# VectorE's short convolution of the sample columns, moved six slots behind its chunk

## The edit

The sample convolution leaves the place ahead of the chunk's own taps. VectorE does it for the `OWNS` chunk that ended six slots ago, after the short taps of the current slot and ahead of what else the slot has (long taps, pair work), into an accumulator `accS` of its own. ScalarE's SiLU of the samples moves from slot s + 3 to slot s + 7. Two semaphores order this: `s_cvS` (convolution done: ScalarE waits for it before the SiLU, and before it overwrites `pres` for the next `OWNS` chunk) and `s_silS` (SiLU done: VectorE waits for it before it overwrites `accS`; TensorE and GpSimd wait for its 24th before they use the samples' q, k and v). The count `s_sil` now counts prompt chunks alone.

```diff
+        accS = sb(dl2, [128, 16, 8])
+        s_cvS, s_silS = sem("s_pcvS"), sem("s_psilS")
...
-            return CONVN[c] + sum(1 for d in OWNS if CONVN[d] <= CONVN[c])
+            return CONVN[c]
...
 # ScalarE, slot s + 1, before the copies to pres
                                 if m > 1:
-                                    e.wait_ge(s_cv, CONVN[OWN_AT[m - 1]])
+                                    e.wait_ge(s_cvS, m - 1)
...
+                        for c in P_END.get(prev(b, j, 7), []):
                             if c in OWNS:
-                                e.activation(out=(kTs, vTs, qTs)[x][:, h, :], in_=acc[CONVN[c] % 2][:, 342:470], func=AF.Silu).then_inc(s_sil, 1)
+                                e.wait_ge(s_cvS, OWNS[c])
+                                e.activation(out=(kTs, vTs, qTs)[c[1]][:, c[0] % 8, :], in_=accS[:].rearrange("p s l -> p (s l)"), func=AF.Silu).then_inc(s_silS, 1)
...
 # VectorE
-                            if c in OWNS and qs[0] == 0:
-                                sv = av[:, 342:470].rearrange("p (s l) -> p s l", l=8)
-                                o.inc(e.tensor_scalar(out=sv, in0=pres[:, :, 3:11], scalar1=pv[:, PV_QW + 4 * fc + 3:PV_QW + 4 * fc + 4], scalar2=None, op0=ALU.mult))
-                                for q in range(3):
-                                    o.wait()
-                                    o.inc(e.scalar_tensor_tensor(out=sv, in0=pres[:, :, q:q + 8], scalar=pv[:, PV_QW + 4 * fc + q:PV_QW + 4 * fc + q + 1], in1=sv, op0=ALU.mult, op1=ALU.add))
...
+                        for c in P_END.get(prev(b, j, 6), []):
+                            if c not in OWNS:
+                                continue
+                            m, fc = OWNS[c], 8 * kind_of(c) + c[0] % 8
+                            cw = [pv[:, PV_QW + 4 * fc + q:PV_QW + 4 * fc + q + 1] for q in range(4)]
+                            e.wait_ge(s_pre, m)
+                            if m > 1:
+                                e.wait_ge(s_silS, m - 1)
+                            o.inc(e.tensor_scalar(out=accS[:], in0=pres[:, :, 3:11], scalar1=cw[3], scalar2=None, op0=ALU.mult))
+                            for q in range(3):
+                                o.wait()
+                                ins = e.scalar_tensor_tensor(out=accS[:], in0=pres[:, :, q:q + 8], scalar=cw[q], in1=accS[:], op0=ALU.mult, op1=ALU.add)
+                                if q == 2:
+                                    ins.then_inc(s_cvS, 1)
+                                else:
+                                    o.inc(ins)
...
 # TensorE before the transposes of n = 16; GpSimd before the squares of the samples
-                                e.wait_ge(s_sil, sil((15, 2, 2)))
+                                e.wait_ge(s_silS, 24)
```

## The program it belongs to

```python
qkv_c, qkv_state = causal_dwconv(qkv, qkv_prev, qkv_conv_w)   # width 4, per channel
qkv_c = jax.nn.silu(qkv_c)
q, k, v = jnp.split(qkv_c, 3, axis=-1)
q = l2_normalize(q...) * (DN_HEAD_DIM ** -0.5); k = l2_normalize(k...)
```

## Where the time went without the edit

| what | value |
|---|---|
| median of 3 runs | 1418.68 us (1414.55 to 1432.13) |
| the profiled execution | 1414.04 us, slowest core 5, span 1412.5 us |
| spans of the 8 cores in it | 1398.1 to 1412.5 us |
| busy share of the span | PE 77%, DVE 62%, ACT 41%, POOL 44% |
| first sample convolution, last | 458.5 us, 940.9 us |

### Its profile

The page is one execution under the profiler, slowest core; times in us unless marked ns, Lnnn a source line. Parts: engine busy times, 40 slices in busy tenths (PEclk is TensorE's granted clock), DMA queues, the critical chain, the costliest instruction groups (busy, mean ns, idle before and its releaser), DMA issues. The chain is left out here.

```text
span 1412.5 us, 32777 instructions; the slowest of 8 cores (1398.1 to 1412.5 us)
## 1 busy us (share of the span) xinstructions
PE 1084.7 (77%) x11260; PEld 643.7 (46%) x11260; DVE 873.9 (62%) x1607; ACT 579.2 (41%) x1243; POOL 628.3 (44%) x684
## 2 busy tenths in 40 slices
PE   1577978877887897778788788789875676599994
PEld 0345544544553554444455555455553343244441
DVE  0245478778778948777866767665541354447774
ACT  0345543443443444343444444344333554233332
POOL 2032077677676733636442332415324221336654
PEclk9888996995997999988999999999978788699997
DMA  9951230230131134111212122412458656957762
GB/s 145 162 88 17 53 48 16 39 49 16 31 56 17 32 54 71 31 35 33 36 33 52 32 38 38 73 34 48 70 93 137 109 90 118 206 179 235 244 208 109
DMA packets 53569, 112.16 MB, mean 79 GB/s; under 512 B 21008, under 2 KB 33680, under 8 KB 50448
## 3 DMA queue, kind: packets, MB, share of 16 engines
q0 software_dynamic: 21648, 66.79, 29.2%
q1 hardware_dynamic: 31760, 43.28, 10.0%
HBM read 156.38 MB, written 21.07 MB: 126 GB/s over the span
## 5 line engine op out<-in xcount | busy, mean ns | idle before, releaser
L651 PE MATMUL ps<-t 128*128 128x345 bf16 (+3 forms) x2496 | 502.4, 345 | 89.5 <-DVE t L1094 50.0
L651 PEld LDWEIGHTS ps<-t 128*128 128x128 bf16 x2496 | 234.1, 103 | 238.0 <-issue 102.7
L1094 DVE SCALAR_TENSOR_TENSOR t<-ps,t 128x342 f32<-128x342 f32 (+1 forms) x360 | 204.6, 568 | 80.0 <-ACT t L861 63.0
L1129 DVE SCALAR_TENSOR_TENSOR t<-t 128x1024 f32<-128x1024 f32 x120 | 162.8, 1357 | 4.7
L1559 PE MATMUL ps<-t 128*128 128x512 bf16 x576 | 132.1, 384 | 3.7 <-DVE t L1739 3.7
L869 ACT CAST t<-t 128x128 bf16<-128x128 f32 x128 | 38.1, 298 | 235.6 <-DVE t L1012 235.1
L210 POOL DMA_DIRECT2D t<-w_blk x76 | 46.2, 608 | 198.4 <-PE ps L651 165.4
L1253 POOL TENSOR_TENSOR t<-t 128x342 bf16<-128x342 bf16 (+1 forms) x72 | 58.7, 815 | 146.2 <-ACT t L885 129.9
L866 ACT ACTIVATE t<-ps,t 128x128 bf16<-128x128 f32 x128 | 47.0, 367 | 156.8 <-PE ps L615 156.8
L1273 POOL TENSOR_SCALAR t<-t 128x128 f32<-128x128 f32 x120 | 105.4, 878 | 12.8 <-POOL t L1275 11.1
L1012 DVE SCALAR_TENSOR_TENSOR t<-t,ps 128x128 f32<-128x128 f32 x128 | 44.1, 344 | 95.9 <-PE ps L618 95.0
(11 more groups left out here) (253 smaller groups left out, 2044.4 us busy)
## 6 DMA issues: line engine op xcount, KB each, us to landing
t<-w_blk POOLq DMA_DIRECT2D x76, 512.0 KB, 5.5
t<-xres SPq DMA_DIRECT2D x18, 512.0 KB, 5.4
y<-t SPq DMA_DIRECT2D x9, 1024.0 KB, 3.9
t<-sdelta SPq DMA_DIRECT2D x16, 512.0 KB, 6.5
odelta_s<-t SPq DMA_DIRECT2D x16, 512.0 KB, 4.5
t<-w_out POOLq DMA_DIRECT2D x3, 2048.0 KB, 25.9
t<-xo POOLq DMA_DIRECT2D x2, 2364.0 KB, 67.8
t<-ck POOLq DMA_DIRECT2D x4, 1024.0 KB, 15.3
```

The costliest lines, as they stand in the source:

```text
L651: ins = e.matmul(out=psb[ci % 2][:, 0:n_], lhsT=wt(w)[:, k, :], rhs=m[:, k, c0:c0 + n_], start=k == 0, stop=k == 15)
L1094: ins = e.scalar_tensor_tensor(out=av[:, 0:w], in0=bk[:, q:q + w], scalar=pv[:, PV_QW + 4 * fc + q:PV_QW + 4 * fc + q + 1], in1=av[:, 0:w] ...
L1129: o.inc(e.scalar_tensor_tensor(out=hv, in0=src, scalar=cw, in1=hv, op0=ALU.mult, op1=ALU.add))
```

## On the chip

| | before | after |
|---|---|---|
| median, same session | 1417.04 us (6 runs) | 1402.03 us (6 runs) |
| profiled execution, slowest core's span | 1414.04 us, 1412.5 us | 1401.88 us, 1400.3 us |
| passes 8 to 15, median over the 8 cores | 515.9 us | 504.9 us |

A forecast was written before the change was run, and what follows sets the result against it. No engine was full: TensorE's work plus its waits set the block. Eight blocks x 1.76 = 14.1 us, less 1.6 for passes 8 to 11, gave 12.5; from one profiled execution of 1414.04 us, 1402. Range 1389 to 1420.

The forecast's parts named there:

- Slot 8, the k chunk: TensorE's wait for the k chunk's short taps shrinks by 1.76 us, from 2.57 to 0.81.
- Slot 12, the v chunk and the new wait: ScalarE's copy waits 0.8 us for the single `pres`, plus 0.2 for the SiLU: 1.0 of 1.76 us given back.
- Slot 14: Part of the loss returns as ScalarE's and VectorE's queues are relieved: 0.5 us, bounds 0 and 1.0.
- Slot 20, the q chunk: Copy delayed from 877.9 to 879.3 by the v convolution; VectorE's taps start 1.76 us earlier than before, not 3.1.
- about 0.8 us or goes: Sign of being right: TensorE's waits for line 1094 in slots 8 and 20 shrink to about 0.8 us or vanish.
- The late block: From one start behind a q chunk to the next takes about 58.8 us instead of 60.6.
- Passes 8 to 11: VectorE has less idle time there to hide the convolution: 0.4 us taken off each of four blocks, 1.6 in all.
- The port: GpSimd and VectorE contend for SBUF: 4.8 us less gain if v convolutions meet squares, 3 us more if present meetings vanish.
- Things costed at nothing: Shorter `s_sil` count, later sample use, semaphore waits and SiLU table loads (18 at line 885; bound 31 us) cost nothing.
- The slack of line 1007's reader: VectorE's line 1007 comes 0.2 to 0.3 us late, within its reader's slack, so TensorE does not wait for it.
- rival 1: All is kept, the `pres` wait absorbed: 15 x 1.76 = 26.4 us, time 1388; fewer clock stretches could add 4 us; chance 0.13.
- Rival 3: Slower: single `pres` delays TensorE through ScalarE's queue, 1.0 us in slot 12, up to 1.5 in 18; 1434 or 1424; chance 0.08.

The follow-up runs named there:

- experiment 6: Two `pres` buffers, with the q chunk's convolution alone four slots behind instead of six, against the kernel before: 1385.17 us, ratio 0.9786.
- experiments 1 and 3: The changed kernel rerun unedited, 1406.4 us; and the changed kernel with two `pres` buffers but the copy still waiting for the last convolution, 1406.12 us.
- experiment 2: The changed kernel with two `pres` buffers, ScalarE's copy waiting for the convolution before last: 1388.55 us, 0.9814 of the kernel before.
- experiment 7: The changed kernel, one `pres`, with the convolution two slots behind its chunk and the SiLU three: 1432.21 us, 1.0125 of the kernel before.

## Looking back

### Why the prediction was right, and where it missed

**Slot 8, the k chunk.** Forecast: 1.76 us less. The stretch from the chunk's end on TensorE to the start of the one that waits for its taps went from 7.24, 7.05 and 7.04 us to 5.35, 5.71 and 5.55 in passes 13, 14 and 15: 1.9, 1.3 and 1.5 less. Of the right size, a fifth of a microsecond too large in the mean. In pass 14 the wait fell to 1.23 and not to 0.81, because VectorE cannot start the taps before ScalarE has written its own. The same moment before (the convolution) and after (the taps):

```profile
847.36 0.29 DVE L1088 TENSOR_SCALAR t<-t 128x128 f32<-128x128 f32 x1 [0.36 <-ACT t L861]
...
842.29 1.25 DVE L1093 SCALAR_TENSOR_TENSOR t<-ps,t 128x340 f32<-128x340 f32 x2 [0.78 <-ACT t L863]
```

VectorE stands idle for ScalarE's tap for 0.78 us, where it was 0.36 before: the 0.42 us between them is what is missing of the 1.76.

**Slot 12, the v chunk and the new wait.** Forecast: the copy 0.8 us late, the SiLU 0.2 more, so 0.76 becomes 1.76. Measured 0.8 us of hold (1.11 against 0.31), the wait at 1.75, and with the buffer doubled 0.95, which leaves 0.19 for the SiLU. Slot 14: forecast 0.5 regained; measured 1.68 to 1.17 in pass 14, but only 1.67 to 1.50 in pass 13.

**Slot 20, the q chunk.** Forecast: the copy 1.4 us late, the taps 1.76 earlier than before. Measured 1.4 us late (1.71 against 0.31). From the q chunk's end to the waiting projection it was 5.91 us and is 5.63: only 0.28 shorter, where the forecast's terms ask for 0.46. The statement that the wait shrinks to "about 0.8 us or goes" failed here: 1.66 us remained. It contradicted the forecast's own arithmetic, by which the taps come only 0.46 us sooner after their chunk: that gives 2.09 - 0.46 = 1.63, which is what was found. "About 0.8" holds for the kernel with two `pres` (0.59).

**The late block.** Forecast 58.8 us from one start behind a q chunk to the next. Measured 936.91 - 878.13 = 58.78. The four late passes gave 1.4, 1.6, 1.8 and 1.7 us in the median core for 1.76 each.

**Passes 8 to 11.** Forecast 1.36 each, 5.4 in all. Measured 1.8, 1.6, 3.2 and -3.1: 3.5 in all. This is the step that missed. The sentence that VectorE idles where the q convolution falls, in slot 23, was read from a late block and carried to all eight. In pass 11 it pushed the pair work into a meeting with GpSimd that costs 2.54 us of waiting and a stretch at half clock. The port was in the range, but at the wrong instruction: it was weighed for the moved multiply-adds (which got shorter, 386 to 356 ns), not for what they push.

**Things costed at nothing.** The table loads stayed 18 in number. Nothing in the trace waits for line 892, the samples' SiLU. The slack of line 1007's reader (line 1012 now, read by 616) did not hold everywhere: from 700 to 945 us TensorE never waits for it, as forecast, but between 520 and 700 us it waits twice, 2.0 us together, which it did not do before.

**The waits and the clock.** The forecast adds up waits alone. TensorE in passes 8 to 15, mean of the 8 cores, read from the traces:

| us | before | after | change | forecast |
|---|---|---|---|---|
| waits for the short taps (1094, now 1093) | 46.0 | 27.8 | -18.2 | -8 x (1.76 + 0.46) = -17.8 |
| waits for ScalarE's copies (908, now 913) | 20.2 | 26.3 | +6.1 | +8 x (1.0 - 0.5) = +4.0 |
| waits for the pair work (1158, now 1174) | 18.0 | 25.9 | +7.9 | not in the sum |
| waits for line 1007, now 1012 | 0.4 | 3.3 | +2.9 | not in the sum |
| waits for line 1068, now 1073 | 2.6 | 0.0 | -2.6 | in the 0.5 of slot 14 |
| all waits | 94.8 | 91.0 | -3.8 | |
| busy | 420.7 | 413.4 | -7.3 | not in the sum |
| time at the lower clock, busy or not | 49.4 | 31.3 | -18.1 | not in the sum |

The term for the taps came out; the one for the copies was 2 us too small. But the longer waits for the pair work and for line 1012, which the forecast put at nothing, take back 10.8 of the 14.7 us that remain, and two thirds of the gain are busy time, with 18 us less at half clock, for which the sum has no term: the clock was named only inside rival 1, at 4 us. That these two cancel, and the total comes out near, is luck in part. The two are also tied to each other. Before, the matmuls behind the 2.09 us wait in slot 20 of pass 14 took 2.40 us and nothing waited for the pair work behind them; after, they took 1.46 and a wait of 0.89 us for line 1174 followed: a slow group had covered it. So the table does not say what the clock alone is worth, and no run changed it alone. It does say why a pass can give more than its waits, as pass 10 does with 3.2 us, of which 0.8 are waits.

**The rivals.** Rival 1's mechanism, everything kept, needs the `pres` wait to be absorbed. It was not; but the kernel that lacks the wait measured 1388.55 us against its 1388. That number is met by luck in part as well: rival 1 has the whole 26.4 us as waits for the taps, and of the 25.5 us of passes 8 to 15 only 16.4 are waits. Rival 3's mechanism, a delay put on TensorE's path through ScalarE's queue, is real, at 1.87 us a pass; it did not decide, since slot 8 saved over 1 us. The forecast's total was met by the profiled executions (12.2 us apart, for 12.5); the passes say 11.0, their repeats in experiments 1 and 3 about 9.6, and the ratios of those runs say 9.5 and 8.2. The true gain is thus 8 to 11 us, 1.5 to 4.5 less than forecast, and the 4.5 us by which pass 11 misses its 1.36 is the size of that.

**A version that beats both.** Experiment 6, two `pres` and the q convolution four slots behind: 1385.17 us, 0.9786 (0.9773 to 0.9799) of the kernel before.

### What to carry to other kernels

Work moved to a later slot keeps its input buffer busy longer: before moving it, compare when it will be through with when the next writer can start, and give the buffer a twin or shorten the distance; here that turned a gain of 9.5 us into one of 26 (experiments 1 and 2). The new place has to be read in each stage of the kernel, not in the calmest. A wait that was not in the list before can turn up once another is gone, as those for the pair work did here. And a wait of TensorE should be priced with the slow matmuls behind it.

### What the runs showed of the hardware

The clock multiplies waits. In experiment 7 1.5 us of added waits in a pass made it 5.6 us longer, 3.6 of it in matmuls that ran at the lower level of 1.2 GHz for part of their time (mean granted clock 0.66 from 865 to 870 us).

GpSimd and VectorE hold each other up by a pairing, not by their load. Line 1311, which touches 2 columns, took 1.71 us when it began while VectorE's long tap was running and 0.73 us when it began 0.14 us ahead of it; line 1174 took 1.98 us beside line 1233 and 0.42 while GpSimd was idle. In both cases the one that came second grew by nearly what the first still had to run: line 1311 began with 1.12 us of the tap left and took 0.98 longer, line 1174 with 1.69 us of line 1233 left and took 1.56 longer, and in experiment 2 line 1291 with 1.20 us of the tap left took 1.05 longer. But the tap that began 0.14 us behind line 1311 took its usual 1.28 us. A shift of some 1.6 us in one instruction list was enough to change both. What exactly decides between held and not held was not tried, so that the order of arrival matters is a reading of these few rows.
